# Prompt-only second PEER product, sample rows gathered by GpSimd, both low halves of each weight tile on GpSimd

**Profiler page.** The page is one execution under the profiler, slowest core; times in us unless marked ns, Lnnn a source line. Parts: engine busy times, 40 slices in busy tenths (PEclk is TensorE's granted clock), DMA queues, the critical chain, the costliest instruction groups (busy, mean ns, idle before and its releaser), DMA issues.

```text
span 2813.8 us, 60813 instructions
## 1 busy us (share of the span) xinstructions
PE 2682.5 (95%) x24969; PEld 2555.7 (91%) x24969; DVE 1144.2 (41%) x2316; ACT 963.1 (34%) x1384; POOL 1773.4 (63%) x734
## 2 busy tenths in 40 slices
PE   5799999989979999999999999999999999999997
PEld 3689999657748999999999999999999999999997
DVE  0450255763246548992776131101132111455134
ACT  1333433341123434443333333333333333323333
POOL 0256676122135775887555777777777777888776
PEclk9899999889989999999999999999999999999999
DMA  9977754577755543444554444555444555555443
GB/s 378 333 252 278 268 177 152 189 277 237 247 194 183 174 155 124 160 164 158 187 179 173 166 163 168 191 180 186 168 161 169 190 188 187 185 185 181 163 161 115
DMA packets 150604, 544.81 MB, mean 194 GB/s; under 512 B 9001, under 2 KB 18873, under 8 KB 121657
## 3 DMA queue, kind: packets, MB, share of 16 engines
q1 hardware_dynamic: 137104, 508.59, 52.3%
q10 hardware_dynamic: 11480, 20.45, 1.9%
q0 software_dynamic: 1872, 13.62, 1.3%
HBM read 518.78 MB, written 23.84 MB: 193 GB/s over the span
## 4 chain that ended last, share of the span: by engine, by line
issue 35%; POOL 35%; PE 22%; DMA 4%; DVE 3%; ACT 1%; POOLq 1%; SPq 0%; ACTq 0%; DVEq 0%
POOL ring_lo L705 34%; PE bank L797 22%; DMA kept<-in_w_ada 3%; DVE staged L2021 1%; PE bank L800 0%; DMA staged<-in_w_ada 0%; POOLq L704 0%; POOLq L709 0%; DVE staged L2145 0%; ACT staged L1530 0%; ACT hi_front L1530 0%; DVE staged L1966 0%; DVE staged L2169 0%; POOL staged L790 0%; DVE staged L2202 0%
## 5 line engine op out<-in xcount | busy, mean ns | idle before, releaser
L705 POOL TENSOR_TENSOR ring_lo<-kept,hi_peer 128x1024 fp32r<-128x1024 f32 x544 | 1370.1, 2541 | 467.2 <-ACT hi_peer L1530 467.2
L1530 ACT ACTIVATE hi_peer<-kept 128x1024 fp32r<-128x1024 f32 x544 | 546.3, 1052 | 1141.9 <-PE bank L797 1141.8
L797 PE MATMUL bank<-h_hi,ring_lo 128*128 128x288 f32 x2848 | 840.5, 295 | 0.0
L797 PE MATMUL bank<-h_hi,hi_peer 128*128 128x288 f32 x2048 | 609.8, 298 | 5.2 <-POOL ring_lo L705 2.6
L797 PE MATMUL bank<-act_hi,hi_peer 128*128 128x288 f32 x2048 | 603.8, 295 | 6.7 <-POOL ring_lo L705 3.6
L797 PE MATMUL bank<-h_lo,hi_peer 128*128 128x288 f32 x2048 | 604.8, 295 | 0.0
L797 PE MATMUL bank<-act_hi,ring_lo 128*128 128x288 f32 x2048 | 603.5, 295 | 0.0
L797 PE MATMUL bank<-act_lo,hi_peer 128*128 128x288 f32 x2048 | 603.2, 295 | 0.0
L797 PEld LDWEIGHTS bank<-h_hi,ring_lo 128*128 128x128 f32 x2848 | 538.6, 189 | 0.0
L705 POOL TENSOR_TENSOR ring_lo<-kept,hi_front 128x1024 fp32r<-128x1024 f32 x100 | 243.7, 2458 | 237.6 <-ACT hi_front L1530 237.6
L797 PEld LDWEIGHTS bank<-act_hi,hi_peer 128*128 128x128 f32 x2048 | 384.0, 188 | 8.4 <-POOL ring_lo L705 8.4
(11 more groups left out here) (247 smaller groups left out, 2938.0 us busy)
## 6 DMA issues: line engine op xcount, KB each, us to landing
kept<-in_peer_u SPq DMA_DIRECT2D x128, 1024.0 KB, 4.8
kept<-in_peer_v SPq DMA_DIRECT2D x128, 1024.0 KB, 5.6
kept<-in_w_ada SPq DMA_DIRECT2D x64, 1024.0 KB, 8.8
kept<-in_w_in SPq DMA_DIRECT2D x50, 1024.0 KB, 4.9
staged<-in_w_ada SPq DMA_DIRECT2D x32, 1024.0 KB, 6.4
kept<-in_w_adaf SPq DMA_DIRECT2D x32, 1024.0 KB, 5.7
kept<-in_w_out SPq DMA_DIRECT2D x16, 1024.0 KB, 5.0
kept<-in_w_q SPq DMA_DIRECT2D x16, 1024.0 KB, 4.8
```

The lines of the kernel that those rows point to most:

```text
L705: pool.tensor_tensor(ring_lo[:, n % RING_SLOTS, cols], ring[n % RING_SLOTS][:, cols], hi_slot(n)[:, cols].bitcast(F32), ALU.subtract).then ...
L797: return pe.matmul(out, lhsT, rhs, start=start, stop=stop)
L1530: return act.activation(out, in_, ACT.Copy)
```

**Starting point.**

- median of three runs: 2818.39 us
- the profiled execution: 2815.61 us, span 2813.8 us
- TensorE busy (matmul): 2682.5 us, 95%
- GpSimd busy: 1773.4 us, 63%
- VectorE busy: 1144.2 us, 41%
- ScalarE busy: 963.1 us, 34%
- granted TensorE clock: 0.975 of full speed over the span
- moved by DMA: 544.81 MB, 193 GB/s of HBM traffic

**Computes.**

```python
def block(args):                       # per token: 128 picked experts
    xt, it, gt = args
    ue = jnp.take(u, it, axis=0)
    act = jax.nn.gelu(jnp.einsum('nd,ned->ne', xt, ue), approximate=False) * gt
    ve = jnp.take(v, it, axis=0)
    return jnp.einsum('ne,ned->nd', act, ve)
```

**Modification.** The dense product with `v` takes only the 256 prompt tokens; its accumulators shrink so that two blocks share a bank, and all of them fit banks 4 to 7. The 32 sample tokens take another way. ScalarE stores their activations to DRAM after each `u` segment. In the last two segments (v2, v3; 64 tiles) GpSimd issues, between the low halves that it still makes, 32 indirect DMAs that fetch the 128 picked activations of each sample token (8 after each of the first four tiles), and 64 that fetch 128 half rows of `v` (4 KB each): four after tiles 4 and 5, and then two after each of 28 tiles between tile 9 and tile 44. TensorE multiplies them in 16 steps of 8 matmuls (fp32, a 128x32 stationary side, 512 columns) into banks 0 to 3, then turns the result with 16 matmuls, and VectorE adds it to the residual.

```diff
-CHUNK = N // 8
+CHUNK = TP // 8
+GATHERS = 16
...
+        def gather_after(m):
+            return [g for g in range(GATHERS) if 8 + g * 5 // 2 == m]
+        def gathers_begun(m):
+            if m in (4, 5):
+                return [(m - 4, g) for g in range(4)]
+            at = [(step, m - 8 - step * 5 // 2) for step in range(GATHERS - 2) if 0 < m - 8 - step * 5 // 2 <= 2]
+            return [(step + 2, g) for step, first in at for g in range(2 * first - 2, 2 * first)]
...
-            lo_tiles(n_q, n_end - n_q)
+            lo_tiles(n_q, n_v2 - n_q)
+            v_halves = T["peer_v"].rearrange("e (h d) -> (e h) d", h=2)
+            for m in range(2 * SEG):
+                lo(n_v2 + m)
+                if m == 0:
+                    pool.wait_ge(S("picks_copied"), 2)
+                    pool.wait_ge(S("side_moved"), 16 + 64)
+                    pool.wait_ge(used, n_v2)
+                if m < 4:
+                    for t in range(8 * m, 8 * m + 8):
+                        pool.indirect_dma_start(picked_acts[:, t, :], None, sample_acts,
+                                                bass.IndirectOffsetOnAxis(ap=pick_at[:, 2, t:t + 1], axis=0)
+                                                ).then_inc(S("side_done"), 16)
+                for step, g in gathers_begun(m):
+                    t, h = 4 * (step // 2) + g, step % 2
+                    if step >= 2:
+                        pool.wait_ge(S("rows_used"), 4 * EARLY_BODIES + step - 1)
+                    pool.indirect_dma_start(rows_in[h][g], None, v_halves,
+                                            bass.IndirectOffsetOnAxis(ap=pick_at[:, h, t:t + 1], axis=0)
+                                            ).then_inc(S(f"rows{h}_landed"), 16)
...
-                        mm = matmul(ps[dt][:, 0:N], w[:, cols], a[:, slot, e, :], first and e == 0 and x == 0,
-                                    last and e == 1 and x == 2)
+                        mm = matmul(v_out(dt), w[:, cols], a[:, slot, e, 0:TP], first and e == 0 and x == 0 and dt % 2 == 0,
+                                    last and e == 1 and x == 2 and dt % 2 == 1)
...
+            def gathered(step):
+                j, h = divmod(step, 2)
+                if step == 0:
+                    pe.wait_ge(S("picks_ready"), 2)
+                    pe.wait_ge(S("gelu_done"), 4 * SEG + 4)
+                pe.wait_ge(S(f"rows{h}_landed"), STATES_LANDED + 64 * (j + 1))
+                for c in range(2):
+                    for g in range(4):
+                        t = 4 * j + g
+                        mm = matmul(ps[2 * h + c][QUAD[g], :], spread_acts[:, t * SM:(t + 1) * SM],
+                                    rows_in[h][g][:, c * 512:(c + 1) * 512], j == 0, j == SM // 4 - 1)
+                mm.then_inc(S("rows_used"), 1)
...
+                if what == "u":
+                    act.wait_ge(S("gelu_done"), (q + 1) * SEG + 4)
+                    if q:
+                        act.wait_ge(S("side_moved"), 16 + 16 * q)
+                    act.dma_start(sample_acts.rearrange("(a b) t -> a b t", b=NK)[:, q * QUARTER:(q + 1) * QUARTER, :],
+                                  acts[q % 2][:, :, TP:N]).then_inc(S("side_moved"), 16)
...
-                a = acts[q % 2][:, bass.ds(i * 8 + at, 2), :]
-                dve.tensor_copy(act_hi[:, n % 2], a).then_inc(S("acts_hi"), 1)
+                a = acts[q % 2][:, bass.ds(i * 8 + at, 2), 0:TP]
+                hi = act_hi[:, n % 2, :, 0:TP]
+                dve.tensor_copy(hi, a).then_inc(S("acts_hi"), 1)
...
-                        gated_add(ps[dt], xo[:, m, :], mods[:, G_C, m, 0:1], mods[:, G_C, m, 1:NS]
-                                  ).then_inc(S("out_taken"), 1)
+                        stt(out=xo[:, m, 0:TP], in0=ps[4 + dt // 2][:, dt % 2 * TP:dt % 2 * TP + TP],
+                            scalar=mods[:, G_C, m, 0:1], in1=xo[:, m, 0:TP], op0=ALU.mult, op1=ALU.add
+                            ).then_inc(S("out_taken"), 1)
```

More of the change, by code:

```diff
@@ L101 @@
 GATE_BODIES = N // GATE_TOKENS // 4
-CHUNK = N // 8
+CHUNK = TP // 8
+GATHERS = 16
+M_PICKS = M_PICKT + 3 * N
+M_PICKED = M_HOT + 2 * CHUNK * QUARTER
 M_SMALL = M_HOT
@@ L105 @@
 assert M_PICKT + 3 * N <= M_X1 and M_SMALL + 1200 <= M_TMP and M_TMP + SM <= ARENA
+assert M_PICKS + 5 * SM <= M_X1 and M_PICKED + SM * SM <= M_TMP and 9 * D // 2 <= 2 * KT * N
 assert N == 4 * GATE_BODIES * GATE_TOKENS and HOT_TOKENS * NK <= 512
@@ L393, in build @@
         gates_dram = nc.dram_tensor("gates_spill", (3, P, N * QUARTER), F32, kind="Internal").ap()
+        sample_acts = nc.dram_tensor("sample_acts", (NK * NK, SM), F32, kind="Internal").ap()
+        pick_at = words(M_PICKS, 3, SM).bitcast(U32)
+        pick_f = words(M_PICKS + 3 * SM, 2, SM)
+        picked_acts = words(M_PICKED, SM, SM)
+        rows_in = [[words(M_H2 + (4 * h + g) * D // 2, D // 2) for g in range(4)] for h in range(2)]
+        spread_acts = words(M_H2 + 4 * D, SM * SM)
+        sample_y = words(M_H2, D)
         acts = [words(M_ACTS + b * QUARTER * N, QUARTER, N) for b in range(2)]
@@ L450, in build @@
         n_end = n_p + len(segments) * SEG
+        n_v2 = n_p + 6 * SEG
+        def gather_after(m):
[5 more added lines that the diff above has]
+            return [(step + 2, g) for step, first in at for g in range(2 * first - 2, 2 * first)]
+        assert sorted(x for m in range(2 * SEG) for x in gathers_begun(m)) == [(g, i) for g in range(GATHERS) for i in range(4)]
+        SAMPLES_TURNED_AT = 8 + (GATHERS - 1) * 5 // 2 + 2
+        assert SAMPLES_TURNED_AT == SEG + 15
         landed = [S(f"slot{i}_landed") for i in range(RING_SLOTS)]
@@ L554, in build @@
         EARLY_BODIES = 4 * EARLY_PARTS
+        STATES_LANDED = 16 * BH // 2
         ada_places = []
@@ L600, in load_early @@
                 if q >= 2 or body or not isinstance(i, int):
-                    sp.wait_ge(S("early_used"), i * 4 + (4 * body + q - 1))
+                    sp.wait_ge(S("rows_used"), i * 4 + (4 * body + q - 1))
                 sp.dma_start(early[q % 2].rearrange("p (k c) -> p k c", k=4),
@@ L649, in _ @@
             sp.wait_ge(used, n_q)
-            sp.dma_start(keys, T["keys"]).then_inc(S("keys_in"), 16)
+            sp.dma_start(keys, T["keys"]).then_inc(S("side_moved"), 16)
             tiles(n_q + RING_SLOTS, T["w_q"], KT - RING_SLOTS, RING_SLOTS)
@@ L720, in _ @@
                     pool.wait_ge(S(f"c_stored{h % 2}"), 16)
-                pool.dma_start(cring[:, h % 2], T["c0"][h]).then_inc(S(f"c_landed{h % 2}"), 16)
+                pool.dma_start(cring[:, h % 2], T["c0"][h]).then_inc(S(f"rows{h % 2}_landed"), 16)
                 if h >= 1:
@@ L729, in _ @@
             pool.wait_ge(S("c_new"), BH)
-            pool.dma_start(T["n_all"], n_out).then_inc(S("n_stored"), 16)
-            pool.wait_ge(S("n_stored"), 16)
+            pool.dma_start(T["n_all"], n_out).then_inc(S("side_done"), 16)
+            pool.wait_ge(S("side_done"), 16)
             for slot in range(2):
@@ L864, in early_step @@
                                     q == k_ == 0, q == k_ == 3)
-                mm.then_inc(S("early_used"), 1)
+                mm.then_inc(S("rows_used"), 1)
             def early_turn(i):
@@ L1038, in _ @@
                 pe.wait_ge(S("s_ready"), h + 1)
-                pe.wait_ge(S(f"c_landed{h % 2}"), 16 * (h // 2 + 1))
+                pe.wait_ge(S(f"rows{h % 2}_landed"), 16 * (h // 2 + 1))
                 for b in range(NB):
@@ L1412, in _ @@
             pe.wait_ge(S("q_free"), KT + 2)
-            pe.wait_ge(S("keys_in"), 16)
+            pe.wait_ge(S("side_moved"), 16)
             for b in range(3):
@@ L1442, in u_tile @@
                     pe.wait_ge(S("gelu_done"), i * 4 + (q * SEG + j + 1))
-                    if q >= 2:
-                        pe.wait_ge(S("out_taken"), 16 * (q - 1) - 8 + j + 1)
                     dense(n0 + j, h2_hi, h2_lo, i, j)
@@ L1465, in u_segment, with v_out, v_tile @@
                             u_tile(i, j)
-            def v_tile(n, i, first, last, taken, gelus=None):
+            def v_out(dt):
+                return ps[4 + dt // 2][:, dt % 2 * TP:dt % 2 * TP + TP]
+            def v_tile(n, i, first, last, taken):
                 w_hi, w_lo, slot = hi_slot(n), ring_lo[:, n % RING_SLOTS], n % 2
-                banks = [4, 5, 6, 7, 0, 1, 2, 3] if gelus else range(8)
-                turns = [(dt, e) for dt in banks for e in range(2)] if first or last else \
+                turns = [(dt, e) for dt in range(8) for e in range(2)] if first or last else \
                     [(dt, e) for e in range(2) for dt in range(8)]
@@ L1478, in v_tile, with turn_samples @@
                         pe.wait_ge(S("lo_ready"), i * 8 + (2 * dense_index(n) + 2))
[L1479 to L1482, removed]
+                    if first and e == 0 and dt % 2 == 0 and taken is not None:
+                        pe.wait_ge(S("out_taken"), taken + (dt + 2))
                     cols = slice((e * 8 + dt) * P, (e * 8 + dt + 1) * P)
```

(85 more changed lines are left out.)

**Estimate beforehand.** TensorE was taken to bound the PEER part, GpSimd the first 43 tiles of v2 and v3. Terms of 365, 328 and 120 us made 813 us where 819 stood, giving about 2812 us, range 2765 to 2865 us.

**Effect.** The edit cost 1.5% of the run time.

The changed kernel takes 2858.72 us, the median of four runs (2851.83 to 2861.07), against 2815.8 us before on the same chips: a ratio of 1.0146, 95% interval 1.0132 to 1.016. It is 1.5% slower; the time lies in the forecast range of 2765 to 2865 us, near its upper end, and on the other side of the kernel before. The profiled execution took 2861.07 us and its span is 2859.3 us.

The account below looks back on a forecast made before the run.

Parts of the forecast that it names:

- The gain of the narrower product: Dense v product: a 256-column matmul adds about 0.119 us, a tile takes 5.7 us instead of 6.4, some 80 us saved.
- the sum: PEER part: v0 and v1 365 us, first 43 tiles of v2 and v3 328, last 21 tiles 120; 813 against 819.
- The price of an issue: GpSimd in v2 and v3: each of 96 indirect DMAs takes 1.08 us, twice a plain DMA's 0.54 us.
- the forecast's own row: GpSimd per tile: a profile row giving two low halves of 2.54 us each, 5.1 us together.
- the forecast's own 328 us: First 43 tiles of v2 and v3: GpSimd's work, 43 x 5.2 + 96 x 1.08 us.
- The step that failed: First 43 tiles of v2 and v3: GpSimd bounds at 328 us, hiding gathered matmuls of 20 to 27 us.
- The strongest way to the other side: First 43 tiles of v2 and v3: at 1.6 us an issue GpSimd needs 378 us, kernel near 2862 us.
- The other bound: GpSimd's issues in v2 and v3: at 0.54 us each the kernel would end near 2770 us.

**Why the prediction was wrong.**

The forecast was 2812 us in a range of 2765 to 2865 us; the kernel took 2858.7 us, inside the range near its upper end, but on the other side of the 2815.8 us of before. The main cause of the slowdown is GpSimd's added in-order work: with all 96 indirect DMAs left out, and its wait for a store moved out of the way with them, the kernel takes 2776.1 us, 83 us less (79 us by the ratios to before). Fetching each row at 128 B instead of 4 KB, with every issue kept, changed nothing (2860.7 us), so it is not the traffic. By the ratios the narrower product brought 73 us, the samples' matmuls cost 34 us, and GpSimd's part cost 79 us.

- **The gain of the narrower product.** Forecast: a 256-column matmul adds 0.119 us, a tile takes 5.7 us, 80 us in all. The tile rate was right: undisturbed tiles end 5.73 us apart. Alone the prompt-only product brought 73 us. In v0 and v1 the saving was 40 us where the sum had 45.
- **The price of an issue.** Forecast: twice the 0.54 us of a plain DMA, 1.08 us. The trace has 0.99 and 1.09 us in the mean of the two kinds, and with the pauses between them an issue took 1.30 us. Two low halves took 4.73 us and not the 5.2 us put in (the forecast's own row gave 5.1), and the errors cancelled: 43 x 4.73 + 96 x 1.30 = 328 us of GpSimd's own work for the first 43 tiles of v2 and v3, the last two segments. That this is the forecast's own 328 us is luck.
- **The step that failed.** "GpSimd becomes the bound there, and the gathered matmuls hide behind it": the stretch was to last as long as GpSimd's own work. It lasted 358.9 us. GpSimd stood still for 36 us in it. It waited 14.7 us for ScalarE's last store of activations, which was issued when u3 had ended, took 11.1 us to land and was not looked at in the forecast; 15.2 us in eight waits for TensorE to have used the rows of the buffer that a gather was to fill; and 5.8 us for ScalarE's high halves, which themselves wait for TensorE. An engine that bounds a stretch through one chain and waits for the bounded engine through another makes their times add in part. The kernel with the row gathers but without the activation gathers shows it apart from the store: the ninth to 43rd tile took 255.5 us, where GpSimd's own work was 240.5 us and TensorE, with the same matmuls and no indirect DMAs, needed 229.7 us. No run took away the waits for the row buffers alone, so their 15.2 us is read from the trace and not from a run. With all indirect DMAs gone, but the gathered matmuls kept, the kernel took 33 us more than the product alone, so those matmuls are no small term either (up to 9 us of it belongs to a fill that the run needed).
- **The rest.** Between the two profiled executions the spans differ by +45.5 us, where the forecast's sum had -6 us. The miss of 52 us lies in four places. Up to the end of u3 the gain was 38 us and not 45. The first 43 tiles went from 279.5 to 358.9 us, 79 us more where the sum had 53. The last 21 tiles went from about 134.5 to 131.5 us (19 tiles read, and two more at their rate), 3 us less where the sum had 14, as the last gathered steps and the turn lie in them. And 7 us came behind the last tile, where the sum had nothing: 5 us of it is GpSimd's closing drain, which lasted 10.13 us in place of 2.85 us.
- **The strongest way to the other side.** It was named as a dearer issue, 1.6 us each, ending near 2862 us. The time came out there by chance: an issue cost 1.30 us, and the waits did the rest. The other bound, 2770 us at 0.54 us an issue, does not follow from the forecast's own terms, which give 2812 - 96 x 0.54 = 2760 us.
- **Where it hurts most.** The 32 gathers of single activations move 128 B per row and stand eight in a row behind each of four tiles, so GpSimd needs 15 us for a tile that TensorE does in 5.7 us. With them left out and the store's wait moved behind the ninth tile, the kernel took 2804.3 us, 0.5% faster than before: they cost 55 us for half a megabyte. With the gathers kept and only the wait of 14.7 us gone from before them, the kernel took 2853.5 us, 5 us less and not clear of noise. By its trace the first two tiles won 13.5 us, and 4 us of that was lost again by the eighth: a GpSimd in arrears ran its low halves back to back, VectorE's cast for the next tile was held for 9.30 us, and TensorE waited 4.29 us for that.

What stays open: TensorE's granted clock was 0.73 over the first 100 us of v2, with stretches at the lower level, 1.2 GHz, when it had stood idle. It waited for GpSimd then, so a part of the slower matmuls was hidden; no run separates it.

**What to carry to other kernels.**

Before giving an engine with a quarter of its time free some new work, lay the work out tile by tile: eight issues behind one tile are paid in full when only two buffers separate the engines, whatever the mean load says (32 x 1.25 us and the wait of 14.7 us make 55 us, and 55 us is what they cost). If a wait for the engine being fed is part of the new work, add the two engines' times in part instead of taking the larger, and look for the store or load that the first new instruction waits on. A gather of a few bytes per row costs the issuing engine as much as one of 4 KB per row, so fetch small things in few DMAs, or select them on an engine that is idle (neither was tried here). Count the end of the kernel as well: it waits for the drain of GpSimd's queue.

**What the runs showed of the hardware.**

- An indirect DMA of 128 rows took GpSimd 0.93 to 0.94 us at its shortest with rows of 128 B and of 4 KB alike, and 1.25 us from one to the next in a burst; a plain one took 0.54 us.
- VectorE's cast of 128x512 (0.42 us) lasted 9.30 us beside four back-to-back tensor operations of GpSimd, and an operation with two inputs (0.69 us) 5.72 us beside two. Both ended within 0.6 us of the end of GpSimd's row of tensor operations, at a pause or an issue. With one unused gather per tile added to a kernel of 2742.6 us, TensorE waited 21.7 us for VectorE and 7.1 us for GpSimd itself, where it had waited 0.6 and 4.1 us.
- The drain that closes GpSimd's queue grew with the number of indirect DMAs and not with their bytes. It took 2.85 to 2.86 us in the three kernels without any (before, the product alone, and the one with the gathered matmuls alone), 8.09 us in the two with 64, and 10.13 to 10.14 us in the three with 96, the one with rows of 128 B among them. The last indirect DMA was issued 21 us ahead of the drain in one of these kernels and 147 to 150 us ahead in the other four, and had landed long before it. The span ended 0.4 us after the last output store had landed without indirect DMAs, 3.5 us after it with 64, and 5.5 us after it with 96.
